# Late softplus and turn of probabilities, value groups in other banks, smaller pieces on VectorE, in a chain of two networks' blocks

**Profiler page.** How to read it: one execution, slowest core, us unless ns; L and a number is a source line. 1 busy time by engine, 2 the same in 40 slices (tenths; PEclk the granted TensorE clock), 3 DMA queues, 4 the chain that set the end, 5 groups by cost and what they waited for, 6 DMA issues and landing times.

```text
span 3194.8 us, 60302 instructions
## 1 busy us (share of the span) xinstructions
PE 3146.2 (98%) x20120; PEld 2807.7 (88%) x20120; DVE 2375.2 (74%) x3975; ACT 1590.6 (50%) x2284; POOL 542.2 (17%) x447
## 2 busy tenths in 40 slices
PE   8999999999999999999999999999999999999997
PEld 8898899999889998899878888888998888888886
DVE  6676577599788987799999776445778878655556
ACT  5764545433444345433444457655767444344442
POOL 1050058100000000000000005886110000000000
PEclk9999999999999999999999999999999999999999
DMA  6435555666887668866655884565666877755444
GB/s 214 151 107 191 184 165 181 209 215 209 278 287 239 210 228 285 293 213 209 202 177 181 294 289 150 188 194 188 182 183 202 302 268 254 248 190 188 149 134 157
DMA packets 183327, 669.88 MB, mean 210 GB/s; under 512 B 21312, under 2 KB 21552, under 8 KB 181664
## 3 DMA queue, kind: packets, MB, share of 16 engines
q1 hardware_dynamic: 150128, 545.91, 50.7%
q0 software_dynamic: 33072, 122.29, 12.5%
HBM read 665.92 MB, written 2.19 MB: 209 GB/s over the span
## 4 chain that ended last, share of the span: by engine, by line
PE 89%; DVE 6%; ACT 3%; issue 2%; DVEq 0%; POOL 0%; ACTq 0%; POOLq 0%
PE PS L588 11%; PE PS L590 10%; PE PS L589 10%; PE PS L602 9%; PE PS L1021 7%; PE PS L1023 7%; PE PS L1025 7%; PE PS L603 5%; PE PS L744 2%; PE PS L746 2%; PE PS L745 2%; PE PS L1195 2%; PE PS L1197 2%; PE PS L1199 2%; PE PS L989 1%
## 5 line engine op out<-in xcount | busy, mean ns | idle before, releaser
L1367 ACT ACTIVATE w_hi<-raw 128x1024 fp32r<-128x1024 f32 x1032 | 1091.7, 1059 | 1313.6 <-PE PS L590 570.7
L1981 DVE TENSOR_TENSOR w_lo<-raw,w_hi 128x1024 fp32r<-128x1024 f32 x872 | 1065.1, 1224 | 539.5 <-ACT w_hi L1367 534.0
L588 PE MATMUL PS<-xt,w_hi 128*128 128x256 f32 x2944 | 849.9, 289 | 4.4 <-DVEq L2114 3.2
L589 PE MATMUL PS<-xt,w_hi 128*128 128x256 f32 x2944 | 832.7, 283 | 0.0
L590 PE MATMUL PS<-xt,w_lo 128*128 128x256 f32 x2944 | 832.5, 283 | 0.0
L588 PEld LDWEIGHTS PS<-xt,w_hi 128*128 128x128 f32 x2944 | 563.9, 192 | 13.7 <-issue 12.0
L602 PE MATMUL PS<-xt,w_hi 128*128 128x512 f32 x1560 | 561.7, 402 | 8.7 <-DVE xt L2027 4.6
L589 PEld LDWEIGHTS PS<-xt,w_hi 128*128 128x128 f32 x2944 | 564.5, 192 | 0.4
L590 PEld LDWEIGHTS PS<-xt,w_lo 128*128 128x128 f32 x2944 | 564.1, 192 | 0.0
L603 PE MATMUL PS<-xt,w_lo 128*128 128x256 f32 x1560 | 437.9, 281 | 0.0
L497 POOL TENSOR_TENSOR w_lo<-raw,w_hi 128x1024 fp32r<-128x1024 f32 x160 | 387.5, 2439 | 291.9 <-ACT w_hi L1367 222.1
(11 more groups left out here) (440 smaller groups left out, 3853.5 us busy)
## 6 DMA issues: line engine op xcount, KB each, us to landing
raw<-in_u_emb SPq DMA_DIRECT2D x256, 512.0 KB, 3.6
raw<-in_v_emb SPq DMA_DIRECT2D x256, 512.0 KB, 4.4
ada<-in_ada_w POOLq DMA_DIRECT2D x144, 512.0 KB, 5.6
raw<-in_xbc SPq DMA_DIRECT2D x96, 512.0 KB, 3.5
raw<-in_z SPq DMA_DIRECT2D x80, 512.0 KB, 4.5
raw<-in_q SPq DMA_DIRECT2D x64, 512.0 KB, 3.5
raw<-in_a_out SPq DMA_DIRECT2D x64, 512.0 KB, 4.4
raw<-in_k SPq DMA_DIRECT2D x48, 512.0 KB, 5.6
```

The costliest lines, as they stand in the source:

```text
L588: pe.matmul(o, w_h, x_h, start=start, stop=False, skip_group_check=True)
L589: pe.matmul(o, w_h, x_l, start=False, stop=False, skip_group_check=True)
L1367: act.activation(w_hi[:, u, :], raw[:, u, :], ACT.Copy).then_inc(hi_done, 1)
L1981: dve.tensor_tensor(w_lo[:, u, :], raw[:, u, :], w_hi[:, u, :].bitcast(F32), ALU.subtract)\
```

**Starting point.**

| | before |
|---|---|
| median of 3 runs | 3196.1 us |
| profiled execution, its time / span | 3196.48 / 3194.8 us |
| TensorE matmul busy | 3146.2 us (98%) |
| VectorE busy | 2375.2 us (74%) |
| ScalarE busy | 1590.6 us (50%) |
| GpSimd busy | 542.2 us (17%) |
| DMA, mean | 210 GB/s |
| granted TensorE clock, mean | 0.996 |
| `w_hi` of one tile, ScalarE | 1059 ns mean |
| `w_lo` of one tile, VectorE | 1224 ns mean |
| `w_lo` of one tile, GpSimd | 2439 ns mean |

**Computes.**

```python
# first block: the decay's softplus and the recurrence's convolution
c = centred_depthwise_conv(x_rec, conv_w[l], conv_b[l])
h_rec = rg_lru(c, ..., fwd_lam[l], False) + rg_lru(c, ..., bwd_lam[l], True)
...
# second block, layer 0: state-space mixer
z, xBC, dt = jnp.split(h @ in_w, ...)
xBC = jax.nn.silu(_causal_depthwise_conv(xBC, conv_w, conv_b))
dt = jax.nn.softplus(dt + dt_bias)
...
x = _layer_norm(ALPHA * x + (1.0 + gate) * y, ln_g[0], ln_b[0])
k, v = jnp.split(x @ kv_w, 2, axis=-1)          # shared keys and values
...
# layer 1: dilated attention, 8 heads x 3 patterns
shift, scale, gate = jnp.split(jax.nn.silu(c) @ ada_w[1] + ada_b[1], 3, axis=-1)
q, z = jnp.split((x * (1.0 + scale) + shift) @ in_w, ...)
p = jnp.exp(s + alibi - m)
o = jnp.einsum("brnhqk,brnkhe->brnqhe", p, v) / den
```

**Change tried.** It has six parts. (a) The softplus of the decays (two parts, VectorE) leaves the recurrent stage and runs behind the low parts of tiles 2 and 3 of the query stage; ScalarE waits for it only before the first decay, and for the halved bias where it waited for both. (b) In q2 the transposes of a head's probabilities move from the end of the first of three blocks into the middle of the second; ScalarE's copies of them come behind the block's first weight tile, not ahead of it. (c) The value groups use banks 2, 3 first and then 0, 1; the wait for the last key halves stands before the second group. (d) The rows of the norm are applied to X in four pieces of 1024 columns between key bodies, where they were two of 2048; a modulation sum moves behind body 3. (e) The step softplus of the convolved stage is cut in five pieces, put between and behind the halves of bodies 1 to 3. (f) A modulation sum there moves ahead of body 1.

```diff
@@ -604,10 +604,12 @@
                 pe.matmul(PS[:, b, 0:S], w_l, x[:, k, 0, :], start=False, stop=False, skip_group_check=True)
                 return pe.matmul(PS[:, b, :], w_h, both, start=False, stop=True, skip_group_check=True)
 
-            def wide_block(name, j, b, x=xt):
+            def wide_block(name, j, b, x=xt, halfway=None):
 
                 for h in range(2):
                     u = 2 * b + h
+                    if h and halfway:
+                        halfway()
                     pe.wait_ge(lo_done, 4 * j + (4 * FIRST_BODY[name] + u + 1))
                     for k in range(8):
                         w = slice(k * P, k * P + P)
@@ -1231,7 +1233,6 @@
             spare_products(28, 0, st_hi[:, 0, :])
             turned_pair("k2", X)
             wide_blocks("k2", sem("halves_added"), WIDE["k2"])
-            pe.wait_ge(sem("halves_added"), 2 + WIDE["k2"] + 24)
             def turn_shifted(c):
 
                 if c >= 4:
@@ -1241,6 +1242,8 @@
                 last.then_inc(xt_turned, 1)
 
             for g in range(2 * DG):
+                if g == 1:
+                    pe.wait_ge(sem("halves_added"), 2 + WIDE["k2"] + 24)
                 if g >= 2:
                     pe.wait_ge(sem("v2_out"), g - 1)
 
@@ -1248,14 +1251,14 @@
                     t = 8 * g + i
                     if 26 <= t < 26 + KC:
                         if t == 26:
-                            pe.wait_ge(sem("x4_done"), 1)
+                            pe.wait_ge(sem("x4_done"), 4)
                         turn_shifted(t - 26)
 
-                token_columns(8 * g, FIRST_BODY["v2"], 2 * (g % 2), 2, after=between)
+                token_columns(8 * g, FIRST_BODY["v2"], 2 - 2 * (g % 2), 2, after=between)
             pe.wait_ge(xt_lo_done, 4 * KC + KC)
             shifted_source = (xt2_hi, xt2_lo)
             token_columns(0, FIRST_BODY["z2"], 4, 1, source=shifted_source)
-            pe.wait_ge(sem("v2_out"), 2 * DG - 1)
+            pe.wait_ge(sem("v2_out"), 2 * DG)
 
             def head_scores(h, groups):
 
@@ -1310,11 +1313,9 @@
                 h, k = i // 3, i % 3
                 pe.wait_ge(act_free, ACT_BLOCKS["q2"] + i + 1)
                 if k < 2:
-                    wide_block("q2", i // 2, i % 2, xt2)
+                    wide_block("q2", i // 2, i % 2, xt2, (lambda: head_probs(h - 1)) if h and k == 1 else None)
                 else:
                     block_product("q2", i // 2, i % 2, PS[:, i % 2, 0:S], shifted_source)
-                if h and k == 0:
-                    head_probs(h - 1)
                 if h and k == 1:
                     head_values(h - 1)
                 if k == 2:
@@ -1464,7 +1465,7 @@
             for u in range(2, 4):
                 high(1, u)
             bodies("rec", start=1, n=NB["rec"] - 1)
-            act.wait_ge(sem("spl_done"), 1)
+            act.wait_ge(sem("bias_halved"), 1)
             act.wait_ge(sem("rstd_done"), 1)
 
             def gate_unit(n):
@@ -1485,6 +1486,7 @@
 
                 dr, c = step // (2 * LC), step % LC
                 if step == 0:
+                    act.wait_ge(sem("spl_done"), 1)
                     act.wait_ge(sem("unit_read"), 8)
                 if step % (2 * LC) < LC:
                     act.activation(aa[:, dr, c, :], rr[:, dr, c, :], ACT.Exp,
@@ -1890,8 +1892,8 @@
 
                 act.wait_ge(tile_used, 4 * f + 8 * g + 8)
                 if g == 0:
-                    act.wait_ge(sem("x4_done"), 1)
-                bank = 2 * (g % 2)
+                    act.wait_ge(sem("x4_done"), 4)
+                bank = 2 - 2 * (g % 2)
                 act.activation(v2n[:, :, g * 512:(g + 1) * 512], PS[:, bank:bank + 2, :], ACT.Copy)\
                     .then_inc(sem("v2_out"), 1)
 
@@ -1949,11 +1951,11 @@
                 h, k = i // 3, i % 3
                 if h > 1 and k == 0:
                     head_high(h - 2)
-                if h and k == 1:
-                    head_probs(h - 1)
                 high(f + 1 + i // 2, 2 * (i % 2))
                 if h and k == 0:
                     head_exp(h - 1)
+                if h and k == 1:
+                    head_probs(h - 1)
                 head_query(i)
                 high(f + 1 + i // 2, 2 * (i % 2) + 1)
             f = FIRST_BODY["b_out"]
@@ -2040,6 +2042,29 @@
                 dve.wait_ge(sem("rms_root"), n + 3)
                 dve.reciprocal(stat[:, 12:14], stat[:, 2:4]).then_inc(sem("rstd_done"), 1)
                 dve.wait_ge(sem("rstd_done"), n + 3)
+
+            def softplus_pieces(o, x, e, t1, t2, t3, twin):
+
+                def reciprocal():
+                    link(dve.tensor_scalar(t1, e, 2.0, None, ALU.add))
+                    link(dve.reciprocal(t1, t1))
+
+                def square():
+                    link(dve.tensor_tensor(twin, t1, e, ALU.mult))
+                    link(dve.tensor_tensor(t1, t1, e, ALU.mult))
+                    link(dve.tensor_tensor(t2, t1, twin, ALU.mult))
+                    link(dve.tensor_scalar(t3, t2, 1.0 / 17, None, ALU.mult))
+
+                def terms(first, end):
+                    for n in range(first, end, -2):
+                        link(dve.scalar_tensor_tensor(t3, t3, 1.0 / n, t2, ALU.add, ALU.mult))
+
+                def last():
+                    link(dve.scalar_tensor_tensor(t3, t3, 1.0, twin, ALU.add, ALU.mult))
+                    link(dve.tensor_scalar(twin, x, 0.0, None, ALU.max))
+                    link(dve.scalar_tensor_tensor(o, t3, 2.0, twin, ALU.mult, ALU.add))
+
+                return reciprocal, square, lambda: terms(15, 7), lambda: terms(7, 1), last
 
             def softplus_parts(o, x, e, t1, t2, t3, twin=None):
 
@@ -2125,16 +2150,12 @@
             dve.wait_ge(tile_used, 6)
             recurrent(2, 0)
             low(2, 1)
-            dve.wait_ge(sem("lam_exp"), 1)
-            decay_parts[0]()
             low(2, 2)
             dve.wait_ge(tile_used, 8)
             recurrent(3, 1)
             low(2, 3)
-            decay_parts[1]()
-            link(dve.tensor_scalar(half_b[:, :], pc[:, PC["gate_b"]:PC["gate_b"] + 4 * LC], 0.5, None, ALU.mult))
-            link(dve.tensor_scalar(spl[:, 6, :], spl[:, 5, :], 8.0, None, ALU.mult))
-            dve.tensor_scalar(spl[:, 7, :], spl[:, 5, :], -8.0, None, ALU.mult).then_inc(sem("spl_done"), 1)
+            dve.tensor_scalar(half_b[:, :], pc[:, PC["gate_b"]:PC["gate_b"] + 4 * LC], 0.5, None, ALU.mult)\
+                .then_inc(sem("bias_halved"), 1)
             bodies("rec", recurrent, 2, NB["rec"] - 2)
 
 
@@ -2174,7 +2195,19 @@
                 link(dve.tensor_tensor_scan(o0, a0, u0, 0.0, ALU.mult, ALU.add))
 
             f = FIRST_BODY["q"] + 1
-            q_work = {9: lambda: inputs(0), 10: lambda: inputs(1), 13: lambda: decay_squares(0), 14: lambda: one_minus(0)}
+
+            def first_decay_part():
+
+                dve.wait_ge(sem("lam_exp"), 1)
+                decay_parts[0]()
+
+            def second_decay_part():
+
+                decay_parts[1]()
+                link(dve.tensor_scalar(spl[:, 6, :], spl[:, 5, :], 8.0, None, ALU.mult))
+                dve.tensor_scalar(spl[:, 7, :], spl[:, 5, :], -8.0, None, ALU.mult).then_inc(sem("spl_done"), 1)
+
+            q_work = {2: first_decay_part, 3: second_decay_part, 9: lambda: inputs(0), 10: lambda: inputs(1), 13: lambda: decay_squares(0), 14: lambda: one_minus(0)}
             for i in range(16):
                 low(f + i // 4, i % 4)
                 if i in q_work:
@@ -2641,8 +2674,11 @@
                 dve.tensor_tensor(w_dt_lo[:, k, :], w_dt[:, k, :], w_dt_hi[:, k, :].bitcast(F32), ALU.subtract)\
                     .then_inc(sem("w_dt_split"), 1)
 
-            def convolved_body(j, banks=(0, 1)):
+            def convolved_body(j, banks=(0, 1), between=()):
                 for b in range(2):
+                    if b:
+                        for work in between:
+                            work()
                     i = 2 * j + b
                     dve.wait_ge(tile_used, 4 * j + (4 * FIRST_BODY["xbc"] + 2 * b + 2))
                     dve.wait_ge(sem("conv_read"), i + 1)
@@ -2663,19 +2699,18 @@
             dve.wait_ge(sem("dt_product"), 1)
             link(dve.tensor_scalar(dtt[:, 1, :], PS[hp, 2, 0:S], pc[hp, PC["dt_bias"]:PC["dt_bias"] + 1], None, ALU.add))
             dve.scalar_tensor_tensor(dtt[:, 0, :], dtt[:, 1, :], -1.0, dtt[:, 1, :], ALU.mult, ALU.min).then_inc(sem("dt_abs"), 1)
-            convolved_body(1)
             mod_sum("down3", ada_part)
             dve.wait_ge(sem("mod_done"), 7)
             link.post(dve.tensor_scalar(mod[:, 32:48], mod[:, 32:48], 1.0, None, ALU.add))
             dve.tensor_scalar(mod[:, 80:96], mod[:, 80:96], 1.0, None, ALU.add).then_inc(sem("mod_done"), 1)
-            dve.wait_ge(sem("dt_exp"), 2)
-            first, second = softplus_parts(dts[:, 0, :], dtt[:, 1, :], dtp[:, 0, :], dtt[:, 0, :], dtp[:, 2, :], dtt[:, 2, :],
```

(33 more changed lines are left out.)

**Outcome.** New time over old: 0.9932, so faster.

The changed kernel took 3174.47 us (median of 4 executions, 3174.03 to 3174.64) against 3195.55 us: a ratio of 0.9932, with a 95% interval of 0.9920 to 0.9945. That is 21 us less. The executions of the kernel before lie 4 to 5 us apart, those of the changed kernel 0.6 us.

A forecast was written before the change was run, and what follows sets the result against it. TensorE was taken as the bound, busy 3146.2 of 3194.8 us, with only idle time to win. Gains of 4.5 + 3.0 + 3.1 + 1.4 + 1.2 = 13.2 us, less 1.2 us given back, led to 3184 us, range 3178 to 3193.

The forecast's parts named there:

- nothing but its idle time can be won: TensorE, busy 3146.2 of 3194.8 us: only its idle time can go, where a removed wait is its own; the work stays.
- transposes of a head, half a block later: Head stage: seven of eight waits for the exponentials, 5.2 us in all, move half a block later; about 4.5 us go.
- softplus out of the recurrent stage: Recurrent stage: blocks wait 3.2 us for the convolution because of the softplus; moved into the query stage, 3 us go.
- value groups in other banks: First value group waits 3.1 us for the last key halves in its banks; in other banks all of it goes.
- key stage in pieces: Key stage: 1.6 us of waits from VectorE lumps, now shorter than one tile; 1.2 us taken as gain.
- convolved stage in pieces: Convolved stage: 1.9 us of waits from VectorE lumps, now shorter than one tile; 1.4 us taken as gain.
- given back: 1.2 us lost again: ScalarE's copies must fit in half a block, and VectorE enters the value stage with less time.
- Half a block in the head stage: Head stage: the transposes move later by about 2.6 us, against a longest wait of 1.3 us.
- The way in which the time was to end near 3197 us: Copies don't fit, query stage starves: 8 us there, 5 us at value stage eat the gain; no separate chance given.

**Why the forecast gain was too small.**

The kernel became 21 us faster (3174.47 against 3195.55 us). The main cause: the change took away five groups of waits that were TensorE's own, 14.4 us of idle time by the view of the waits, and brought only one new wait, of 0.4 us, in a program where TensorE is busy 98% of the time; and each wait had cost more than its idle time. The forecast of 3184 us, 12 us less than before, had the places and the direction right and the price of a wait wrong.

The step that failed is the first sentence of the forecast, that "nothing but its idle time can be won". Busy time fell too, by 7.7 us from 3146.2 to 3138.5, with the same 20120 products. It has three parts: 3.1 us of lower clock behind two long waits, about 3.4 us for the stop and start of the stream at 14 waits, and 1.2 us at the start of the kernel. The second is what the other two leave of the 7.7; two runs with the clock of the changed kernel show it by themselves.

1. The lower clock behind the long waits. In the profiled execution of the kernel before, TensorE was idle for 2.99 us in the recurrent stage and 3.15 us before the first value group; behind each it ran for about 3.5 us at 1.2 GHz (granted clock 0.91 over 20 us), which cost 1.5 and 1.6 us. Without the waits the clock was 1.00 there. With spare products (products that nobody reads) in both waits, and nothing else changed but that one loop is written out, the clock was 1.00 behind both and the kernel before took 3192.37 us against 3195.93 us; in the trace 2.8 of 3.9 us were gained at these two waits. The Trainium skill, page "TensorE: Matmul & The Clock Gate", section "What's actually happening", says that the rate depends on how busy the engine has lately been, and that the number of slow matmuls at a kernel's start varies from run to run. The traces agree: the clock stayed full where spare products filled the waits, and the starts differed as told under 3. The Trainium skill, same page, section "Wait — 56ns, not 53.3ns?", gives 426.7 ns from start to start for 512 columns at the lower level. The trace agrees: products of 512 columns stood 0.43 us apart behind the wait of 3.15 us. Such a wait is not always followed by the lower clock: with the softplus put back alone a wait of 2.98 us left the clock at 1.00 in the profiled execution.

2. The stop and start of the stream. With the transposes of the probabilities put back alone, TensorE's idle time rose by 4.6 us and the kernel's time by 6.3 us (3180.80 us), at full clock: about 0.25 us more for each of seven stops than the idle time shows. With the pieces on VectorE undone alone, four short waits, 3.5 us in sum, came back and the convolved and the key stage were 4.7 us longer together. The rows show why: a product's row of 0.40 us overlaps the next, 0.23 us behind it, so when the stream stops 0.16 to 0.17 us of lost time stand as busy, and the start behind it is slower (behind the wait of 3.15 us the second product starts 0.34 us behind the first, where 0.23 us is usual). The Trainium skill, page "Perfetto Trace Analysis", section "Tensor Engine Instruction (MATMUL, LD_WEIGHTS)", says that the end of a product in the profile is an estimate; that is why the starts are to be compared.

3. The lower clock at the start. Before the first block 1.2 us were gained where no edit acts: of 14 weight loads there the median took 337 ns before and 190 ns after, which are the times of a weight load at the lower and at the full clock. So the full clock came later in the kernel before. The same place moved by up to 0.7 us among the variants of the changed kernel: by 0.5 us with a later full clock where the pieces were undone, and by 0.7 us with a wait for a DMA where the old banks were put back. Why the full clock came later is open, and this part of the gain is not shown to be the change's.

The terms, against what was measured (the last column is by how much the products behind the place start earlier):

| term | forecast | idle time gone | gone in the trace |
|---|---|---|---|
| transposes of a head, half a block later | 4.5 us | 4.6 us | 6.6 us |
| softplus out of the recurrent stage | 3.0 us | 3.2 us | 4.9 us |
| value groups in other banks | 3.1 us | 3.1 us | 6.9 us with the key stage's pieces |
| key stage in pieces | 1.2 us | 1.6 us | (with the row above) |
| convolved stage in pieces | 1.4 us | 1.9 us | 2.8 us, or 2.5 us with the new wait below |
| given back (measured: the new wait) | -1.2 us | -0.4 us | -0.3 us |
| start of the kernel | none | 0 | 1.2 us |

So the sums of idle time were right to a few tenths. The forecast took only 1.4 of 1.9 and 1.2 of 1.6 us for the two stages in pieces, and 1.2 us off for new waits; neither caution was needed. These make 2.3 us: 14.3 us of idle time went, where 12.0 had been forecast. The rest of the error is the price of a wait beyond its idle time (about 6.5 us) and the 1.2 us at the start: 10.0 us, the distance of the 22.0 us by which the span fell from the forecast 12.0. Half a block in the head stage, which the forecast put at 2.6 us, takes 2.8 us in the rows; that changes nothing, since the longest wait was 1.3 us. The new wait of 0.4 us, in the expert stage, is not there with the softplus put back alone, so it may belong to that part; how is open. In the places where the work was put it gave nothing back, since it fell into idle time. The timeline of VectorE in the query stage of the changed kernel shows it for the softplus:

```profile
74.33 1.23 DVE L1983 TENSOR_TENSOR w_lo<-raw,w_hi 128x1024 fp32r<-128x1024 f32 x1 [3.24 <-ACT w_hi L1368]
75.47 0.17 DVE L2072 TENSOR_SCALAR spl<-spl 128x16 f32<-128x16 f32 x1
...
76.58 0.59 DVE L2080 SCALAR_TENSOR_TENSOR spl<-spl 128x16 f32<-128x16 f32 x3
78.86 1.23 DVE L1983 TENSOR_TENSOR w_lo<-raw,w_hi 128x1024 fp32r<-128x1024 f32 x1 [1.69 <-ACT w_hi L1368]
```

VectorE waits 3.24 us for a tile there; with a softplus part between two tiles it still waits 1.69 us. And in q2 the copies of a head's probabilities end, by the timeline of ScalarE, 1.5 us behind the transposes, while TensorE has the second half of a block of products to make:

```profile
3051.11 1.06 ACT L1368 ACTIVATE w_hi<-raw 128x1024 fp32r<-128x1024 f32 x1 [1.17 <-PE PS L603]
3052.07 1.01 ACT L1941 ACTIVATE pT<-PS 128x1024 f32<-128x1024 f32 x1
3052.98 0.27 ACT L1943 ACTIVATE pT<-PS 128x128 f32<-128x128 f32 x1
```

The way in which the time was to end near 3197 us (each head waiting 1 us for the copies, the query stage without tiles because of the late softplus) did not occur: no such wait is in the view.

What stays open is how often the clock falls behind a wait of this length. The kernel before took 3194.4 to 3199.3 us in its executions, the changed kernel 3174.0 to 3174.6; with the old banks or the softplus alone put back the four executions lay 2.3 and 3.6 us apart, and only the shortest of each has a profile, with the clock at 1.00. That the longer ones had a fall is argued from their times and from the spare products, not seen in a trace. The waits are not the only places that vary: at the start of the second block, where no edit acts, the clock fell behind waits of 1.13 and 1.86 us in the kernel before and stayed at 1.00 in the profiled execution with spare products, which are elsewhere.

**What to carry to other kernels.**

Where one engine is busy for 98% of the span, price a wait on it by the distance between the starts on both sides less the usual distance, not by the idle time in the row, and look at the granted clock of the stretch behind it: here 14.4 us of idle time were worth about 21 us. Here it paid to put small work on another engine where that engine itself waits for a tile, and to send a group that had to wait for a buffer to another buffer. If a wait of some 3 us can't be removed, products that nobody reads can keep the clock up: the kernel before with 48 of them was 3.6 us shorter, 2.8 us of it at the two waits by the trace. And compare the starts of two profiled executions before a gain there is put down to a change: 1.2 us of this one were a longer stretch at the lower clock.

**What the runs showed of the hardware that had not been expected.**

Two waits of 2.98 and 2.99 us, in the same place of the same stage, were followed by the full clock in one profiled execution and by about 3.5 us at 1.2 GHz in the other. In the kernel before the clock also fell behind shorter waits, of 1.13 and 1.86 us, at the start of the second block. A reciprocal of 64 x 256 values took 1745 ns on VectorE, where the other operations of the same softplus, sums and products of that size, took 411 to 422 ns; it is longer than any of the other pieces into which this softplus was cut.
